# The last two blocks' gates as concurrent row tiles, with two banks and another engine for the query units

### What is the reference?

```python
xn = rmsnorm(x) * g1
rg_x, rg_y, q, k, v, g_lr, g_out, m_a, m_b = split(xn @ w_in)
xc = causal_dwconv(rg_x)                       # 8 blocks of 128 channels
r = sigmoid(blockdiag(xc, wa) + ba)            # 16 diagonal blocks of 64 x 64:
i = sigmoid(blockdiag(xc, wx) + bx)            #   "gates"
log_a = -8 * r * softplus(-lam)
h = scan(h = exp(log_a) * h + sqrt(1 - exp(2 * log_a)) * i * xc)
log_alpha = log_sigmoid(g_lr @ w_gate + b_gate) / 16
state = decayed_keys.T @ x_tokens @ w_v        # GLA state before the own tokens
o = gla(q, k, v, log_alpha, state)
```

### What was edited?

`half_gate` is gone: blocks 6 and 7 (`KB - 2`, `KB - 1`) use `gates`, both halves concurrently into `bA` and `bB`. For that the query and key units leave banks 0 to 2 and alternate between `b6` and `b7`, with two semaphores of their own. Queries are copied by VectorE. `zown` runs inside `kx_first`, which now waits only for the half in `bB` at its start and for the other half ahead of the first `y`. The orders on ScalarE and VectorE are rearranged to fit.

```diff
--- before.py
+++ after.py
@@ -116,7 +116,7 @@
 
 
 NB = 3
-OWN_UNITS = (list(range(U_Q, U_V)) + list(range(U_GO, U_DN)))
+OWN_UNITS = (list(range(U_RGY, U_V)) + list(range(U_GO, U_DN)))
 OWN_NR = {u: i for i, u in enumerate(OWN_UNITS)}
 
 
@@ -283,6 +283,7 @@
             return [sem(f"{n}{i}") for i in range(k)]
 
         w_loaded, unit_done, bank_free = sems("w_loaded", RING), sems("unit_done", RING), sems("bank_free", NB)
+        qk_free = sems("qk_free")
         x0_loaded, x_loaded = sems("x0_loaded", 3), [None] + [sem(f"x_loaded{k}") for k in range(1, KB)]
         head_loaded = sems("head_loaded")
         g1_loaded, head_hi, head_done = (sem(n) for n in ("g1_loaded", "head_hi", "head_done"))
@@ -356,14 +357,16 @@
 
         def bank(u):
 
+            if u < U_RGY:
+                return (b6, b7)[(u - U_Q) % 2]
             return b7 if u == U_GO else banks[:, OWN_NR[u] % NB]
 
         def free(u):
 
-            return bank_free[OWN_NR[u] % NB]
+            return qk_free[(u - U_Q) % 2] if u < U_RGY else bank_free[OWN_NR[u] % NB]
 
         def freed(u):
-            return free(u), OWN_NR[u] // NB + 1
+            return free(u), (u - U_Q) // 2 + 1 if u < U_RGY else OWN_NR[u] // NB + 1
 
         @block.sync
         def _(sp):
@@ -538,7 +541,8 @@
                 gates_ready(m)
                 if m == KB - 3:
                     pe.wait_ge(g_done, NPT)
-                pe.wait_ge(ext_done, 2 * m + 6)
+                if m < KB - 2:
+                    pe.wait_ge(ext_done, 2 * m + 6)
                 pe.wait_ge(tr_done, 2 * m)
                 pe.wait_ge(ti_done, 2 * m)
                 for n in range(3):
@@ -546,16 +550,6 @@
                         ins = row_tile(out, m, h, n)
                         if n == 2:
                             ins.then_inc(gate_mm, 1)
-
-            def half_gate(m, h):
-
-                if h == 0:
-                    gates_ready(m)
-                pe.wait_ge(tr_done, 2 * m + h)
-                pe.wait_ge(ti_done, 2 * m + h)
-                for n in range(3):
-                    ins = row_tile(bB, m, h, n)
-                ins.then_inc(gate_mm, 1)
 
             def tokens(i):
                 return slice((NPT - 1 - i) * P, (NPT - i) * P)
@@ -685,8 +679,8 @@
 
             def zown():
 
-                pe.wait_ge(er_done, NPT)
-                pe.wait_ge(kd_done, NPT)
+                pe.wait_ge(*freed(U_K + 2))
+                pe.wait_ge(*freed(U_K + 3))
                 pe.wait_ge(glo_done, 4)
                 for h in range(H):
                     ins = mm((b6, b7)[h // 2][:, (h % 2) * L:(h % 2 + 1) * L], blk(wgs, h, DK), glo, start=True, stop=True)
@@ -698,7 +692,10 @@
                 s = SLOT[u]
                 pe.wait_ge(*loaded(u))
                 if out is None:
-                    if OWN_NR[u] >= NB:
+                    if u < U_RGY:
+                        if u >= U_Q + 2:
+                            pe.wait_ge(*freed(u - 2))
+                    elif OWN_NR[u] >= NB:
                         pe.wait_ge(bank_free[OWN_NR[u] % NB], OWN_NR[u] // NB)
                     out = bank(u)[:, 0:n]
                 for k in range(KB):
@@ -723,21 +720,20 @@
             carry(NPT - 2)
             keys(NPT - 1, range(KB // 2))
             suffix(NPT - 1)
+            gates(KB - 2)
             keys(NPT - 1, range(KB // 2, KB))
-            half_gate(KB - 2, 0)
 
             pe.wait_ge(xn_done, 4)
+            pe.wait_ge(er_done, NPT)
             q(0)
+            pe.wait_ge(kd_done, NPT)
             q(1)
-            half_gate(KB - 2, 1)
             q(2)
             q(3)
             key(0)
-            half_gate(KB - 1, 0)
             key(1)
+            gates(KB - 1)
             key(2)
-            zown()
-            half_gate(KB - 1, 1)
             key(3)
 
             def y(j):
@@ -749,8 +745,8 @@
 
             def kx_first():
 
-                pe.wait_ge(ti_done, 2 * KB)
-                pe.wait_ge(tr_done, 2 * KB)
+                pe.wait_ge(ti_done, 2 * KB - 1)
+                pe.wait_ge(tr_done, 2 * KB - 1)
                 n = 0
                 for t in range(NPT):
 
@@ -760,7 +756,12 @@
                         ins = kx_step(c, t)
                         if t == NPT - 1:
                             ins.then_inc(kx_mm, 1)
+                    if t == 0:
+                        zown()
                     if t in Y_AMONG:
+                        if n == 0:
+                            pe.wait_ge(ti_done, 2 * KB)
+                            pe.wait_ge(tr_done, 2 * KB)
                         y(n)
                         n += 1
 
@@ -1050,10 +1051,6 @@
                 for k in range(KB):
                     a(blk(XN, k, L), blk(XN, k, L), ACT.Identity, scale=par("g1", k)).then_inc(xg_done, 1)
 
-            def q_copy(h):
-                act.wait_ge(*done(U_Q + h))
-                a(q_t[:, h * L + L_W:(h + 1) * L], bank(U_Q + h)[:, 0:W], ACT.Copy).then_inc(free(U_Q + h), 1)
-
             def tokens_hi(t):
                 act.wait_ge(xt_loaded[t], 16)
                 if t == NPT - 1:
@@ -1069,7 +1066,7 @@
 
                 act.wait_ge(gate_mm, 2 * m + 1 + h)
                 act.wait_ge(w_done, m)
-                b, r = (bA if m < KB - 2 and h == 0 else bB), row_half(h)
+                b, r = (bA, bB)[h], row_half(h)
                 a(view3(rt[r]), b[r], ACT.Tanh, scale=0.5, bias=d(0, m)[r]).then_inc(tr_done, 1)
 
             def ti_half(m, h):
@@ -1079,7 +1076,7 @@
                     act.wait_ge(rgo_done, KB)
                 else:
                     act.wait_ge(scan_done, min(m, KB - 2))
-                b, r, other = (bA if m < KB - 2 and h == 0 else bB), row_half(h), row_half(1 - h)
+                b, r, other = (bA, bB)[h], row_half(h), row_half(1 - h)
                 i = gate_i(m)
                 a(view3(i[r]), b[other], ACT.Tanh, scale=0.5, bias=d((1, 5)[h], m)[other]).then_inc(ti_done, 1)
 
@@ -1147,28 +1144,22 @@
             conv_start(KB - 1)
             decay(NPT - 1)
             decay_exps(KB - 3)
+            tr_half(KB - 2, 0)
             ti_half(KB - 2, 0)
-            tr_half(KB - 2, 0)
+            ti_half(KB - 2, 1)
+            tr_half(KB - 2, 1)
             act.preload_act_table_set(LN_EXP)
             root(KB - 3)
-            act.wait_ge(k_mm, NPT)
-            q_copy(0)
-            q_copy(1)
             act.preload_act_table_set(TANH_EXP)
-            ti_half(KB - 2, 1)
-            tr_half(KB - 2, 1)
-            q_copy(2)
+            tokens_hi(0)
+            tokens_hi(1)
             decay_tanh(KB - 2)
             decay_exps(KB - 2)
-            q_copy(3)
-            tokens_hi(0)
+            ti_half(KB - 1, 1)
+            tr_half(KB - 1, 1)
             ti_half(KB - 1, 0)
             tr_half(KB - 1, 0)
-            tokens_hi(1)
-            tokens_hi(2)
-            ti_half(KB - 1, 1)
-            tr_half(KB - 1, 1)
-            for t in range(3, NPT):
+            for t in range(2, NPT):
                 tokens_hi(t)
             act.preload_act_table_set(LN_EXP)
             root(KB - 2)
@@ -1415,6 +1406,10 @@
                     s = x3[:, :, l:l + n]
                     v.tensor_tensor(s, s, rbc[:, c:c + n].unsqueeze(1).broadcast_to([P, KB, n]), ALU.mult).then_inc(xn_done, 1)
 
+            def q_copy(h):
+                dve.wait_ge(*done(U_Q + h))
+                v.tensor_copy(q_t[:, h * L + L_W:(h + 1) * L], bank(U_Q + h)[:, 0:W]).then_inc(free(U_Q + h), 1)
+
             def k_copy(h):
                 dve.wait_ge(*done(U_K + h))
                 v.tensor_copy(k_t[:, h * L:(h + 1) * L], bank(U_K + h)[:, 0:L]).then_inc(free(U_K + h), 1)
@@ -1527,33 +1522,40 @@
                     rg_lo(j + 3)
 
             decayed_keys(NPT - 2)
+            input_gate(KB - 3)
             log_gates_split(NPT - 1)
-            input_gate(KB - 3)
             own_norm()
-            conv(KB - 1)
+            conv(KB - 1, (0, 1))
             evaluate(KB - 3)
+            conv(KB - 1, (2,))
             decayed_keys(NPT - 1)
+            q_copy(0)
             keys_split(0)
+            q_copy(1)
             keys_split(1)
+            input_gate(KB - 2)
+            q_copy(2)
+            keys_split(2)
+            q_copy(3)
             inputs(KB - 3)
             recurrence(KB - 3)
-            input_gate(KB - 2)
+            k_copy(0)
+            k_copy(1)
+            tokens_lo(0)
+            tokens_lo(1)
             evaluate(KB - 2)
-            k_copy(0)
-            keys_split(2)
-            tokens_lo(0)
-            k_copy(1)
-            tokens_lo(1)
+            k_copy(2)
+            k_copy(3)
+            keys_split(3)
             tokens_lo(2)
-            k_copy(2)
+            keys_split(4)
+            tokens_lo(3)
             input_gate(KB - 1)
-            for t in range(3, 5):
-                keys_split(t)
-                tokens_lo(t)
-            k_copy(3)
-            for t in range(5, NPT):
-                keys_split(t)
-                tokens_lo(t)
```

(5 more changed lines are left out.)

### Where does the old version spend its time?

One profiled execution on the slowest core, in us unless ns is written; L12 is line 12 of the kernel. 1 busy time (PEld: TensorE's weight loads), 2 busy tenths in 40 slices (PEclk: granted clock), 3 DMA queues, 4 the chain that ended last, 5 costly groups with the idle time before them and its releaser, 6 DMA issues.

```text
span 535.3 us, 10561 instructions; the slowest of 8 cores (531.7 to 535.3 us)
## 1 busy us (share of the span) xinstructions
PE 518.8 (97%) x3641; PEld 474.1 (89%) x3641; DVE 275.8 (52%) x534; ACT 268.1 (50%) x436; POOL 33.8 (6%) x51
## 2 busy tenths in 40 slices
PE   6999999999999999999999999999999999999995
PEld 5988798898897788888777999999999999999994
DVE  3969757877767869492423424011225555552101
ACT  4956398898788899732124213000226555552000
POOL 0283200000000111000000000000000000000000
PEclk8999999999999998999999999999999999999998
DMA  7933411011010496333244448999988989999981
GB/s 222 306 123 119 126 42 46 2 45 45 1 51 6 118 321 210 134 42 118 80 158 132 167 139 253 299 293 294 294 272 270 294 292 294 291 296 294 296 278 66
DMA packets 27236, 95.38 MB, mean 178 GB/s; under 512 B 3352, under 2 KB 4184, under 8 KB 27184
## 3 DMA queue, kind: packets, MB, share of 16 engines
q1 hardware_dynamic: 24480, 86.41, 51.1%
q0 software_dynamic: 2272, 7.43, 4.5%
q10 hardware_dynamic: 432, 0.87, 0.5%
HBM read 93.02 MB, written 1.71 MB: 177 GB/s over the span
## 4 chain that ended last, share of the span: by engine, by line
PE 76%; DVE 8%; ACT 7%; issue 5%; DMA 1%; DVEq 0%; ACTq 0%; SPq 0%
PE banks L707 44%; PE banks L507 7%; PE banks L509 7%; PE banks L508 7%; PE banks L829 3%; DVE rg_xc L1382 2%; DVE rg_mult L1507 2%; PE banks L530 1%; DMA x_raw<-in_x 1%; ACT rg_xc L1020 1%; PE banks L852 1%; DVE rg_i_b L1500 1%; DVE rg_mult L1477 1%; ACT rg_mult L1118 1%; PE banks L826 1%
## 5 line engine op out<-in xcount | busy, mean ns | idle before, releaser
L707 PE MATMUL banks<-xn,w_raw 128*128 128x131 f32 x768 | 86.8, 274 | 0.0
L707 PEld LDWEIGHTS banks<-xn,w_raw 128*128 128x128 f32 x768 | 86.7, 189 | 0.0
L707 PE MATMUL banks<-xn_own,w_raw 128*128 128x131 f32 (+1 forms) x640 | 83.5, 282 | 0.4 <-ACT gla_q L1055 0.4
L707 PEld LDWEIGHTS banks<-xn_own,w_raw 128*128 128x128 f32 x640 | 79.1, 193 | 4.2 <-issue 2.9
L507 PE MATMUL banks<-x_hi,w_hi 128*128 128x348 f32 x192 | 63.0, 328 | 3.5 <-DVE x_lo L1331 3.5
L508 PE MATMUL banks<-x_lo,w_hi 128*128 128x348 f32 x192 | 62.4, 325 | 0.0
L509 PE MATMUL banks<-x_hi,w_lo 128*128 128x348 f32 x192 | 62.4, 325 | 0.0
L707 PE MATMUL banks<-ffn_act,w_raw 128*128 128x129 f32 x384 | 44.0, 274 | 0.0
L707 PEld LDWEIGHTS banks<-ffn_act,w_raw 128*128 128x128 f32 x384 | 43.5, 191 | 0.0
L507 PEld LDWEIGHTS banks<-x_hi,w_hi 128*128 128x128 f32 x192 | 36.8, 191 | 5.3 <-issue 4.6
L1382 DVE SCALAR_TENSOR_TENSOR rg_xc<-rg_ext,params,rg_xc 128x1044 f32<-128x1044 f32 x24 | 31.3, 1305 | 15.6 <-ACT rg_xc L1020 14.0
(11 more groups left out here) (293 smaller groups left out, 928.6 us busy)
## 6 DMA issues: line engine op xcount, KB each, us to landing
w_raw<-in_w SPq DMA_DIRECT2D x154, 512.0 KB, 5.5
x_raw<-in_x SPq DMA_DIRECT2D x7, 522.0 KB, 11.2
x_tokens<-in_x_tokens POOLq DMA_DIRECT2D x7, 512.0 KB, 8.4
w_raw<-in_w SPq DMA_DIRECT2D x2, 384.0 KB, 8.4
xn_own<-in_x_own ACTq DMA_DIRECT2D x1, 592.0 KB, 3.7
x_own<-in_x_own POOLq DMA_DIRECT2D x1, 592.0 KB, 5.4
x_raw<-in_x SPq DMA_DIRECT2D x3, 174.0 KB, 5.0
rg_gate_weights<-in_rg_gates POOLq DMA_DIRECT2D x8, 64.0 KB, 2.1
```

Source lines behind the costliest of these rows:

```text
L707: ins = mm(out, blk(raw[s], k, P), rhs(k), start=first and k == 0, stop=last and k == KB - 1)
```

### How long did it take before?

| | |
|---|---|
| median of 3 runs | 538.64 us |
| the profiled execution | 536.93 us |
| its span on the slowest core | 535.3 us |
| spans of the 8 cores | 531.7 to 535.3 us |
| TensorE matmul busy | 518.8 us (97%) |
| VectorE busy | 275.8 us (52%) |
| ScalarE busy | 268.1 us (50%) |
| granted TensorE clock, median of the dies | 0.996 and 0.992 |

### What happened to the run time?

The kernel needs nearly the same time, 0.34% more.

Over 20 runs of each, the changed kernel takes 539.97 us (median) and the kernel before 537.66 us. The ratio is 1.0034, with a 95% interval of 1.0022 to 1.0045: about 1.8 us more, where 3.5 us less had been forecast. (Both series held a few disturbed runs, which the ratio leaves out.) The profiled execution took 538.27 us; its slowest core is core 3.

A forecast was written before the change was run, and what follows sets the result against it. TensorE was taken to set the time: 5.5 us saved at most, less 2.5 us of new waits, leaves 3.0 us, plus 0.5 us for the last key unit, giving 535.1 us (range 532.0 to 538.5).

The forecast's parts named there:

- The row tiles: Gates of the last two blocks: two pairs of concurrent halves instead of four half gates save TensorE 3.9 us.
- The waits of half gates for ScalarE: Last two blocks' gates: waits for ScalarE to empty the one shared bank group, 1.2 us in all, should go.
- of a key unit for a query copy: Key units: a 0.4 us wait of TensorE for a query copy should go.
- some slack: VectorE and ScalarE behind TensorE have room, so the end moves by as much as TensorE saves, 3.0 us.
- 3.0 us were to pass through: Gain ahead of keys times x: 5.5 us saved less 2.5 us of new waits, carried through to the end.
- tokens so late that TensorE waits for them: Keys times x: token low parts slip by more than 5 us behind VectorE's copies; the kernel ends near 541 us.
- the sum: Ahead of keys times x: 5.5 us saved at most, less 2.5 us of new waits, leaves 3.0 us.
- The new small waits: New TensorE waits from the last log-gate split to the start of keys times x, taking back 2.5 us.
- the log-gate split: Last log-gate split, now behind the input gate on VectorE: its low part comes late, TensorE loses 1.2 us.
- the decayed keys: Second query unit: TensorE must wait 0.9 us for the last decayed keys.
- the last tanh quarters: Start of keys times x: the last tanh quarters come close, a new TensorE wait of 0.4 us.
- The forecast extra of 0.5 us: Last key unit, 3.89 us for x16 against 2.25 before it: a denser order may cure this; 0.5 us added.

### Why was the prediction wrong?

**The row tiles save what was forecast.** A gate with both halves concurrent takes TensorE 2.0 us, as one half alone did, so the two last gates save 2 x 1.95 = 3.9 us. The Trainium skill, "TensorEngine Tiling (Array Packing)", Theoretical Speedup, gives up to 2x where the small dimension is 64 or less; the trace agrees, 12 records in 2.03 us against 6 in 2.02. The waits of half gates for ScalarE (1.2 us) and of a key unit for a query copy (0.4 us) went as well.

**The step that failed: that VectorE and ScalarE behind TensorE's saved work had some slack, so that the end moves by as much.** It was said without measuring that slack. It was 0.2 to 0.4 us on four cores of the kernel before, and 0.9 us on the four whose clock had been lower just ahead of it, where 3.0 us were to pass through. TensorE's fourth block of keys times x reuses the PSUM bank of the first, which ScalarE copies out only after the last block's tanh, two exponentials and a table load, and these wait for the recurrence of block 6 at the end of VectorE's list. On core 0 of the kernel before, the copy let TensorE go at 222.99 us and TensorE came at 223.26. In the changed kernel TensorE is ready for the fourth block 2.2 us earlier in the mean, counted from the gate of block 5 (57.1 us behind it against 59.3), but the block starts at 59.9, and every core waits 1.8 to 3.1 us for the copy. That is the main cause of the missing gain: with only the first two of these copies moved ahead of the exponentials the changed kernel takes 535.9 us, a ratio of 0.9973 (0.9956 to 0.9989) to the kernel before instead of 1.0034, and the wait is gone; the same move in the kernel before gives 1.001 (0.9993 to 1.0027). The Trainium skill, "PSUM — Partial Sum Buffer", Engine vs sequencer instructions, says that ScalarE's and VectorE's queues are strictly first in, first out; the trace agrees: on core 3 TensorE had finished all three first blocks by 221.9 us, ScalarE went on with the two exponentials and the table load that stood ahead, and the copy came in its turn at 224.77.

**The chain itself became longer.** The prediction saw the danger only as tokens so late that TensorE waits for them, and no core waits for those. What came late is the recurrence. From the gate of block 5 the copy could let TensorE go after 58.6 to 58.9 us before, and lets it go after 59.3 us or more in the changed kernel. Two waits of VectorE stand ahead of the last recurrence. It idles 1.1 to 3.2 us until the last key unit is there to be copied, with splits of keys and tokens queued behind. On six of the eight cores it then waits 0.3 to 1.7 us for ScalarE's split of the third tokens, which the changed order put behind all four tanh quarters of the last gate. With two splits moved ahead of that key copy the fourth block starts at 58.2 to 58.8 us on seven cores, and the time is equal to that of the kernel before, 1.0001 (0.9982 to 1.0020). With 7/8 of the key weights not loaded the key copy comes earlier, VectorE waits 1.1 to 2.9 us for the token split instead, and the start stays at 59.3 to 59.4 us on seven cores. So the wait for the token split sets that floor, though no run moved the split itself.

**Waits for weights were left out of the sum.** The key units wait for their weights, 1.2 to 3.1 us a core. They are real but lie in the shadow of the pinned chain: with 7/8 of the key weights not loaded these waits fell from 17.8 us over the eight cores to 7.3, and TensorE merely waited 3.1 us at the copy instead; the time was no better, 1.0040 (1.0014 to 1.0067). Part of them would not have shown even without that chain: on core 1 of that run, with no wait for weights, TensorE waited 1.7 us for the last gate's tanh instead. Only on two cores of the changed kernel, 0 and 4, was the start of the fourth block much later (61.7 and 60.8 us behind the gate of block 5). There a key unit came late by a wait of 3.0 and 2.4 us for its weights, and then ran for 3.9 and 3.5 us instead of 2.25, with a granted clock of 0.91 over 185 to 205 us; what each of the two cost was not separated. Why the weights come late is open: holding three token loads until the third query unit was done did not cure it.

**The new small waits** were sized well for the log-gate split (1.2 us forecast, 1.26 measured), and too high for the decayed keys (0.9 against 0.33). The 0.4 us forecast for the last tanh quarters at the start of keys times x did not appear in the changed kernel; with most of the key weights left out it was 0.5 to 1.7 us on five cores.

**Slower rather than equal.** Two things are seen. The chain is 0.5 us longer or more, as said, and the fourth block starts 0.6 us later in the mean. And after the wait TensorE's granted clock falls on some cores: its mean over 222 to 240 us is 0.91 on three of eight cores (0, 2 and 3), which costs them 1.5 us between the fourth block and the unit behind it (6.5 us against 5.0); before, no core has it there. The cores that have one or both, 0, 2, 3 and 4, are the four slowest of the profiled execution (535.3 to 536.7 us against 531.4 to 534.1), and the time is that of the slowest. With most of the key weights left out six of eight cores have the fall. No profile without a long wait at the copy has it. This fits, but the fall was not produced or removed by itself, so its share in the 1.8 us stays open. The forecast extra of 0.5 us for a better clock in the key units rested on one core of one execution. Over 185 to 205 us four cores had 0.92 to 0.96 before and two have 0.91 in the changed kernel: it was fewer cores, but those two are among the slowest.

### What carries over to other kernels?

When one engine is busy 97% of the time, a saving on it counts only up to the slack of the others at the next place where it needs them. Read that slack from the trace before forecasting: take the time at which the releasing instruction ends and the time at which the busy engine comes, at each buffer that is used again; a place that is missing from the list of waits can still have only 0.3 us of slack. And look at what stands ahead of the releasing instruction in its engine's order: here two copies of 0.7 us, moved ahead of work that nobody waited for so soon, made a loss of 0.3% a gain of 0.3%.

### What was not expected of the hardware?

Leaving out transfer and its waits did not make the kernel faster: 1.0040 (1.0014 to 1.0067) against 1.0034 (1.0022 to 1.0045), which these runs cannot tell apart. With 7/8 of the key units' weights not loaded TensorE reached its wait earlier, waited 3.0 to 3.15 us on seven cores where it had waited 1.8 to 3.1, and behind the wait six cores instead of three were granted a mean clock of 0.91 over 18 us in the profiled execution. TensorE's clock has two levels, 1.2 and 2.4 GHz; part of that stretch ran at the lower, with a granted clock of 0.50 over 226 to 228 us on core 2 of the changed kernel and matmuls of 0.63 us instead of 0.39. The length of the wait alone did not decide it: cores 1, 5 and 6 of the changed kernel waited 3.0, 3.1 and 3.0 us and kept 1.00, while core 3 waited 1.8 us and fell to 0.91.
